# Four norms whose 1/rms is applied behind the next product, in a two-layer streaming trunk

## The chip, the cores and the metric

The kernel runs on one core of a Trainium2 chip. The metric is the device time of one launch in microseconds (us), the median of several runs. All times below are in us unless marked otherwise, and positions in the trace are counted from the start of the profiled span.

## What is computed

Two layers, each of which adds three things to a residual x of 256 tokens by 1024 channels, every one behind an RMS norm of its own:

```python
def rms_norm(x, g):
    y = x * rsqrt(mean(x * x, -1) + EPS)
    return y * g

for l in range(2):
    x = x + mixer_block(rms_norm(x, mix_norm_g[l]), ...)                    # ends in y @ w_out
    x = x + memory_cross_attention(rms_norm(x, xattn_norm_g[l]), mem_k, mem_v, w_q[l], w_o[l])
    h = rms_norm(x, ffn_norm_g[l])
    if l == 0:
        x = x + swiglu(h, w_gu_dense, w_down_dense)                         # D_FF 2816
    else:
        x = x + moe_swiglu(h, w_router, w_gu_moe, w_down_moe)               # 8 experts of 3584, 2 a token
return rms_norm(x, final_norm_g)
```

The attention has 4 heads of 256 over 256 memory tokens: softmax of (h @ w_q) times mem_k over 16, times mem_v, @ w_o. swiglu is (silu(gate) * up) @ w_down. Everything is fp32.

## The kernel before

It is written by engine, and every wait is a semaphore put in by hand; an engine works through its own list in the order of the code.

**Products.** An fp32 operand is split into a high and a low part (hi and lo, both of a format that TensorE multiplies at full rate), and a product is three matmuls: hi x hi, hi x lo, lo x hi. The weights come in pieces of 1 MB (128 x 2048), by SyncE's queue, into 7 buffers `raw`. For each piece ACT writes `w_hi` (L350, `hi_upto`), DVE writes `w_lo` = raw - w_hi (L355, `lo_upto`), into one of 3 pairs of buffers; a high split waits until the product three pieces back is done (`used`). So splits may run two pieces ahead (AHEAD), and where in ACT's and DVE's lists a split stands decides what waits behind it.

**Stages.** Per layer: the mixer's input product (9 pieces; before the first one the memory's keys and values), pooling and convolutions, the output product `wout` (4 pieces, L1476-1478), a norm, `wq` (4 pieces of 48 matmuls, each 256 columns wide, L1360-1362), attention, `wo` (4 pieces of 24 matmuls, each 512 wide, L1372-1374), a norm, and then in layer 0 the dense FFN, in layer 1 the router and the MoE. The dense FFN has 11 blocks j of a gate and an up piece (48 matmuls each, L1360-1362) and a down piece (24, L1582-1584), the down of block j one block later. ACT takes the silu out of PSUM (L773), DVE multiplies it with up (L1181, `f_a`), ACT and DVE split the result into `f_hi` (L778) and `f_lo` (L1184), which are the stationary tiles of down. The MoE runs 42 pieces per expert; tokens are gathered by one-hot matmuls (L1632, L1633) from `tok_hi` (ACT, L784) and `tok_lo` (DVE, L1222).

**A norm** between two products: DVE adds the product to the residual `res` as the two halves c of 512 channels are done, two token tiles t each (L1114 behind wout, where the group norm's factor goes in as well; L925, L926 behind wo); ACT squares token tile 0 (L531), DVE tile 1 (L882); DVE adds the sums (L894), ACT takes the root (L534), DVE the reciprocal (L896) and writes xn = res * rstd * gain, four tiles (L904). TensorE transposes xn in 16 tiles of 128 x 128 (L1341), four for each half and token tile, ACT writes `act_hi` (L540) and DVE `act_lo` (L914), and the next product begins.
Norms are numbered: 0 and 1 are layer 0's mixer and the memory, 2 and 3 layer 0's attention and FFN, 4 layer 1's mixer, 5 and 6 its attention and MoE, 7 the last. The four of the change are 2, 3, 5 and 6.

## Time and profile before

| | us |
|---|---|
| runs: median (lowest, highest) of 3 | 1623.79 (1620.0, 1624.55) |
| the profiled execution | 1622.62 |
| its span in the trace | 1620.8 |
| TensorE busy | 1532.5, 95% |
| DVE busy | 1258.4, 78% |
| ACT busy | 1008.1, 62% |
| POOL busy | 66.8, 4% |
| granted clock of TensorE, mean of the span | 0.972 |

How the rows below are read. PE is TensorE's matmul side, DVE is VectorE, ACT ScalarE, POOL GpSimd; L1360 is line 1360 of the kernel. A timeline row has the start, the duration, the engine, line and operation, what is written and read (out<-in), the shapes, how many are merged in the row, and in brackets the idle time ahead of it and what ended that. Matmuls overlap: the time that one takes in a row of them is the distance of two starts, not the duration. A row of the table of stretches has the stretch from:to, its length, then for PE, its weight loads (PEld), DVE, ACT and POOL the busy time and in brackets the number of instructions, then the granted clock of TensorE as a share of 2.4 GHz (0.50 is 1.2 GHz), the mean busy share of the DMA engines and GB/s. A row of the groups by line has the line, engine, operation, out<-in, shapes, count, then busy us and the mean ns of one, then the idle time before them and what ended it.

### The profile page before, as it was taken

To read this page: it belongs to the slowest core of one execution; us is meant where nothing else is said; L and a number is where in the kernel's file an instruction comes from. 1 tells how busy PE (TensorE), PEld (TensorE's weight loads), DVE (VectorE), ACT (ScalarE), POOL (GpSimd) and SP (SyncE) were. 2 spreads that over 40 slices of the span, in tenths; PEclk is the share of its full clock that TensorE was granted. 3 is DMA by queue.
4 is the path that set the end of the run, shared out by engine and by line. 5 is a ranking of instruction groups with operands and counts; after the bars stand their busy time and mean duration, and the time that the engine had idled before them with its cause. 6 is when DMAs were issued, how large, how long until landed. Compare 5 with 4: busy or idle time off the path is not lost.

```text
span 1620.8 us, 21289 instructions
## 1 busy us (share of the span) xinstructions
PE 1532.5 (95%) x8017; PEld 1317.8 (81%) x8017; DVE 1258.4 (78%) x1012; ACT 1008.1 (62%) x862; POOL 66.8 (4%) x88
## 2 busy tenths in 40 slices
PE   6897989999899797999999999999999999999993
PEld 6896879999798686888888888888888888888883
DVE  5987564444659645888988888888888888888886
ACT  5344444333454444777777777777777777777774
POOL 3200003000020001000000000000000000000000
PEclk9998999999999897999999999999999999999997
DMA  9643439955443334899999999999999999999993
GB/s 348 219 158 121 139 127 326 337 182 183 156 156 105 117 105 169 333 375 359 397 388 355 396 387 353 395 378 365 394 376 366 394 372 374 395 369 375 395 371 140
DMA packets 211361, 476.06 MB, mean 294 GB/s; under 512 B 8082, under 2 KB 32835, under 8 KB 211313
## 3 DMA queue, kind: packets, MB, share of 16 engines
q1 hardware_dynamic: 203568, 448.82, 76.5%
q0 software_dynamic: 6304, 21.26, 3.9%
q10 hardware_dynamic: 1440, 5.31, 0.8%
q8 instruction: 33, 0.54, 0.1%
q14 instruction: 16, 0.12, 0.0%
HBM read 454.92 MB, written 20.45 MB: 293 GB/s over the span
## 4 chain that ended last, share of the span: by engine, by line
issue 60%; PE 32%; DVE 5%; ACT 1%; DMA 1%; POOL 0%; POOLq 0%; SPq 0%; DVEq 0%; ACTq 0%
PE bank L1360 6%; PE bank L1361 6%; PE bank L1362 6%; DVE z L984 1%; PE bank L1372 1%; PE bank L1374 1%; PE bank L1373 1%; DVE w_lo L355 1%; PE bank L1341 1%; PE bank L1583 1%; PE bank L1582 1%; PE bank L1584 1%; PE bank L1455 1%; PE bank L1519 1%; PE bank L1535 1%
## 5 line engine op out<-in xcount | busy, mean ns | idle before, releaser
L355 DVE TENSOR_TENSOR w_lo<-raw,w_hi 128x2048 fp32r<-128x2048 f32 (+1 forms) x422 | 960.7, 2287 | 265.9 <-ACT w_hi L350 265.9
L350 ACT ACTIVATE w_hi<-raw 128x2048 fp32r<-128x2048 f32 (+1 forms) x422 | 807.0, 1914 | 285.4 <-PE bank L1655 105.4
L1653 PE MATMUL bank<-w_hi,xe_hi 128*128 128x512 f32 x896 | 355.0, 396 | 1.2 <-DVE w_lo L355 1.0
L1655 PE MATMUL bank<-w_hi,xe_lo 128*128 128x512 f32 x896 | 350.2, 391 | 0.0
L1654 PE MATMUL bank<-w_lo,xe_hi 128*128 128x512 f32 x896 | 349.7, 390 | 0.0
L1360 PE MATMUL bank<-act_hi,w_hi 128*128 128x256 f32 x816 | 235.6, 289 | 8.2 <-issue 4.2
L1361 PE MATMUL bank<-act_lo,w_hi 128*128 128x256 f32 x816 | 233.8, 287 | 0.0
L1362 PE MATMUL bank<-act_hi,w_lo 128*128 128x256 f32 x816 | 233.7, 286 | 0.0
L1653 PEld LDWEIGHTS bank<-w_hi,xe_hi 128*128 128x128 f32 x896 | 168.9, 188 | 37.7 <-DVE w_lo L355 4.1
L1655 PEld LDWEIGHTS bank<-w_hi,xe_lo 128*128 128x128 f32 x896 | 168.5, 188 | 36.0
L1654 PEld LDWEIGHTS bank<-w_lo,xe_hi 128*128 128x128 f32 x896 | 168.9, 188 | 33.7
L1678 PE MATMUL bank<-w_hi,a_hi 128*128 128x512 f32 x448 | 175.7, 392 | 0.0
L1680 PE MATMUL bank<-w_hi,a_lo 128*128 128x512 f32 x448 | 174.5, 389 | 0.0
L1679 PE MATMUL bank<-w_lo,a_hi 128*128 128x512 f32 x448 | 174.4, 389 | 0.0
L1360 PEld LDWEIGHTS bank<-act_hi,w_hi 128*128 128x128 f32 x816 | 159.8, 196 | 10.1 <-issue 4.8
L1361 PEld LDWEIGHTS bank<-act_lo,w_hi 128*128 128x128 f32 x816 | 159.8, 196 | 0.5
L1362 PEld LDWEIGHTS bank<-act_hi,w_lo 128*128 128x128 f32 x816 | 159.6, 196 | 0.0
L1680 PEld LDWEIGHTS bank<-w_hi,a_lo 128*128 128x128 f32 x448 | 84.1, 188 | 17.6
L1679 PEld LDWEIGHTS bank<-w_lo,a_hi 128*128 128x128 f32 x448 | 84.1, 188 | 17.0
L1678 PEld LDWEIGHTS bank<-w_hi,a_hi 128*128 128x128 f32 x448 | 84.1, 188 | 16.9
L984 DVE SCALAR_TENSOR_TENSOR z<-hpad,par,z 128x256 f32<-128x256 f32 x138 | 66.6, 545 | 0.4
L812 ACT ACTIVATE sil<-bank 128x512 f32<-128x512 f32 x56 | 33.4, 596 | 39.4 <-PE bank L1655 39.4
(248 smaller groups left out, 1249.2 us busy)
## 6 DMA issues: line engine op xcount, KB each, us to landing
raw<-in_w_gu_moe_dram SPq DMA_DIRECT2D x227, 1024.0 KB, 7.4
raw<-in_w_down_moe_dram SPq DMA_DIRECT2D x112, 1024.0 KB, 7.4
raw<-in_w_gu_dense_dram SPq DMA_DIRECT2D x22, 1024.0 KB, 5.1
raw<-in_w_in_dram SPq DMA_DIRECT2D x16, 1024.0 KB, 8.6
raw<-in_w_down_dense_dram SPq DMA_DIRECT2D x11, 1024.0 KB, 4.9
x_sorted<-stat POOLq DMA_DIRECT2D x17, 512.0 KB, 12.5
raw<-in_w_mem_kv_dram SPq DMA_DIRECT2D x8, 1024.0 KB, 6.7
raw<-in_w_out_dram SPq DMA_DIRECT2D x8, 1024.0 KB, 4.8
```

The lines of the kernel that those rows point to most:

```text
L350: nc.scalar.activation(w_hi[q % SPLIT][:, 0:n], raw[q % RAW][:, 0:n], ACT.Copy).then_inc(hi_done, 1)
L355: nc.vector.tensor_tensor(w_lo[q % SPLIT][:, 0:n], raw[q % RAW][:, 0:n], w_hi[q % SPLIT][:, 0:n].bitcast(F32), ALU.subtract).then_inc(lo_d ...
L984: ins = nc.vector.scalar_tensor_tensor(out=acc, in0=src, scalar=w, in1=acc, op0=ALU.mult, op1=ALU.add)
L1360: mm(dst, hi[:, k, cols], act_hi[:, k0 + k, :], start=begin, stop=False, skip_group_check=True)
L1361: mm(dst, hi[:, k, cols], act_lo[:, k0 + k, :], start=False, stop=False, skip_group_check=True)
L1362: ins = mm(dst, lo[:, k, cols], act_hi[:, k0 + k, :], start=False, stop=end, skip_group_check=True)
L1653: mm(dst, xe_hi[:, kk, :], hi[:, k, :], start=kk == 0, stop=False)
L1654: mm(dst, xe_hi[:, kk, :], lo[:, k, :], start=False, stop=False)
L1655: ins = mm(dst, xe_lo[:, kk, :], hi[:, k, :], start=False, stop=kk == KD - 1)
L1678: mm(bank[4 + o][:, :], ah, hi[:, k, w], start=begin, stop=False)
L1679: mm(bank[4 + o][:, :], ah, lo[:, k, w], start=False, stop=False)
L1680: ins = mm(bank[4 + o][:, :], al, hi[:, k, w], start=False, stop=end)
```

## The change

For norms 2, 3, 5 and 6, xn becomes res * gain alone (DVE, 512 columns a tile), written ahead of the sums, the root and the reciprocal. The factor 1/rms of a token is applied later:

- attention: as a scale per partition of the Exp that takes the scores out of PSUM, and in the maxima that it subtracts;
- dense FFN: the factors go on a diagonal, are summed over the partitions by one matmul with ones, copied out by ACT (`rstd_all`), and DVE multiplies gate and up by them; silu then runs in place in SBUF, and one more DVE multiply makes `f_a`;
- router: the ranking is made from logits without the factor, the Exp gets it as a scale, and ACT scales xn before `tok_hi`.

All squares are ACT's, written to `stat`. Half 0 of xn (two token tiles, 8 transposes) is transposed inside the last wout or wo piece, ahead of that piece's last tile. Half 1 is transposed after two of four column blocks of the first wq piece; in the FFN after half of gate 0, which is therefore made in two halves; at the router, its first token tile ahead of it and its second after four of the eight blocks. Weight splits move later: the one for the last piece that would run ahead goes behind the first steps of the norm, the FFN's third behind `rstd_all`, two of the MoE's behind `tok_hi` on ACT and behind the picks and the gather on DVE. The router's weights are split before the norm, not after. Three unused tiles and a wider `small` are put between others, so that `rows`, `par`, `stat`, `z` and with them `f_sil`, `f_a`, `f_hi` and `f_lo` begin at multiples of 64 bytes; they began 32 bytes behind one. `act_hi`, `act_lo`, `w_hi`, `w_lo` and the MoE's `xe_*` and `a_*` already did.

```diff
+LEAN = (2, 3, 5, 6)
...
         cst = sb("cst", [P, C_ALL])
+        sb("to_64_bytes_cst", [P, 8])
         rows = sb("rows", [P, 3, P])
         par = sb("par", [P, NROW + 2 * NCW])
+        sb("to_64_bytes_par", [P, 8])
         pool_bd = sb("pool_bd", [P, 2 * NPOOL, P])
         wr = sb("wr", [P, KD, E])
-        small = sb("small", [P, 64])
+        small = sb("small", [P, 80])
...
+        sb("to_next_64_bytes", [P, 8], scope=dense)
         stat = sb("stat", [P, 8, S], scope=dense)
         zeros = stat[:, 7, 0:P]
+        squares = [stat[:, 2 * t:2 * t + 2, :].rearrange("p b s -> p (b s)") for t in range(NT)]
+        rstd_diag, rstd_all = stat[:, 4, :], stat[:, 5, :]
...
-                hi_upto(q0 + N_SQ - 1 + AHEAD)
+                hi_upto(q0 + N_SQ - 2 + AHEAD)
...
+                hi_upto(q0 + N_SQ - 1 + AHEAD)
+                for c in range(2):
+                    for t in range(NT):
+                        tile_squares(norm_i, n0 + 2, c, t)
+                    norm_split(norm_i, (c,))
+                root(norm_i)
...
-                                                   scale=1.0 / 16, bias=top_neg[:, i:i + 1],
+                                                   scale=rstd16[:, t:t + 1], bias=top_neg[:, i:i + 1],
...
                 if layer == 0:
 
                     q0, n0 = BASE[0]["ffn"]
                     preload(ACT.Silu)
+                    act.wait_ge(r_sum, 1)
+                    nc.scalar.activation(rstd_all, bank[4][:, 0:S], ACT.Copy).then_inc(r_all, 1)
                     for j in range(NF):
                         g = q0 + ffn_piece("gate", j)
                         hi_upto(g + AHEAD)
-                        act.wait_ge(used, g + 1)
-                        if j >= 2:
-                            act.wait_ge(f_prod, j - 1)
-                        nc.scalar.activation(f_sil[j % 2][:, :], pair[j % 2][0][:, :], ACT.Silu).then_inc(f_silu, 1)
+                        act.wait_ge(f_gate, j + 1)
+                        nc.scalar.activation(f_sil[j % 2][:, :], f_sil[j % 2][:, :], ACT.Silu).then_inc(f_silu, 1)
                         hi_upto(g + 1 + AHEAD)
...
-            act.wait_ge(s_wr, 16)
-            nc.scalar.activation(wr_hi[:, :, :], wr[:, :, :], ACT.Copy).then_inc(wr_split, 1)
+            act.wait_ge(norm_r, len(LEAN))
+            for t in range(NT):
+                nc.scalar.activation(xn[:, t, :], xn[:, t, :], ACT.Copy, scale=rstd[:, t:t + 1]).then_inc(tok_scaled, 1)
+            act.wait_ge(tok_scaled, NT)
+            nc.scalar.activation(tok_hi[:, :, :], xn[:, :, :], ACT.Copy).then_inc(tok_split, 1)
             hi_upto(MOE0 + AHEAD_E - 1)
-            nc.scalar.activation(tok_hi[:, :, :], xn[:, :, :], ACT.Copy).then_inc(tok_split, 1)
             preload(ACT.Exp)
             act.wait_ge(margins, 1)
-            nc.scalar.activation(ex[:, :, :], diff[:, :, :], ACT.Exp).then_inc(r_exp, 1)
+            for t in range(NT):
+                ins = nc.scalar.activation(ex[:, t, :], diff[:, t, :], ACT.Exp, scale=rstd[:, t:t + 1])
+            ins.then_inc(r_exp, 1)
...
+            def gained(n, c, t):
+
+                cols = slice(c * 512, (c + 1) * 512)
+                nc.vector.tensor_tensor(xn[:, t, cols], res[:, t, cols], gain[:, cols], ALU.mult).then_inc(norm_x, 1)
+
...
-                lo_upto(q0 + N_SQ - 1 + AHEAD)
+                lo_upto(q0 + N_SQ - 2 + AHEAD)
...
+                tile_of(norm_i, 0)
+                add_conf(0, 0).then_inc(res_added, 1)
+                first_gained(norm_i, 0)
+                dve.wait_ge(out_half, layer + 1)
+                add_conf(0, 1).then_inc(pair_free[m0 % 2], 1)
+                second_gained(norm_i, 0, m0)
+                tile_of(norm_i, 1)
+                add_conf(1, 0).then_inc(res_added, 1)
+                norm_split(norm_i, (0,))
+                dve.wait_ge(used, q0 + N_SQ)
+                add_conf(1, 1).then_inc(pair_free[m1 % 2], 1)
+                first_gained(norm_i, 1)
+                second_gained(norm_i, 1, m1)
+                lo_upto(q0 + N_SQ - 1 + AHEAD)
+                sums(norm_i)
+                norm_split(norm_i, (1,))
+                rooted(norm_i)
+                link(nc.vector.tensor_scalar(rstd16, rstd, 1.0 / 16, None, ALU.mult))
...
+                    for t in range(NT):
+                        ins = nc.vector.tensor_scalar(rstd_diag[:, t * P:(t + 1) * P], ident, rstd[:, t:t + 1], None, ALU.mult)
+                    ins.then_inc(r_diag, 1)
                     q0, n0 = BASE[0]["ffn"]
+                    on_both = rstd_all.rearrange("p (b s) -> p b s", b=1).broadcast_to([P, 2, S])
+
+                    def blocks(t):
+                        return t[:, :].rearrange("p (b s) -> p b s", b=2)
+
                     for j in range(NF):
+                        lo_upto(q0 + ffn_piece("gate", j) + AHEAD)
+                        dve.wait_ge(used, q0 + ffn_piece("gate", j) + 1)
+                        if j == 0:
+                            dve.wait_ge(r_all, 1)
+                        gate, up = (blocks(t) for t in pair[(j + 1) % 2])
+                        nc.vector.tensor_tensor(blocks(f_sil[j % 2]), gate, on_both, ALU.mult).then_inc(f_gate, 1)
                         lo_upto(q0 + ffn_piece("up", j) + AHEAD)
                         dve.wait_ge(used, q0 + ffn_piece("up", j) + 1)
-                        dve.wait_ge(f_silu, j + 1)
                         if j >= 2:
                             dve.wait_ge(f_ahi, j - 1)
-                        ins = nc.vector.tensor_tensor(f_a[j % 2][:, :], pair[j % 2][1][:, :], f_sil[j % 2][:, :], ALU.mult)
+                        link(nc.vector.tensor_tensor(blocks(f_a[j % 2]), up, on_both, ALU.mult))
+                        dve.wait_ge(f_silu, j + 1)
+                        ins = nc.vector.tensor_tensor(f_a[j % 2][:, :], f_a[j % 2][:, :], f_sil[j % 2][:, :], ALU.mult)
                         ins.then_inc(f_prod, 1)
...
-            dve.wait_ge(wr_split, 1)
-            nc.vector.tensor_tensor(wr_lo[:, :, :], wr[:, :, :], wr_hi[:, :, :].bitcast(F32),
-                                    ALU.subtract).then_inc(wr_split, 1)
-            lo_upto(MOE0 + AHEAD_E - 1)
...
+            lo_upto(MOE0 + AHEAD_E - 2)
...
             gather_lo(0)
+            lo_upto(MOE0 + AHEAD_E - 1)
...
+                            if between is not None and (c, t) == (1, 1):
+                                between()
...
-                out_rows(q0 + 3, 0, (6, 7), n0 + 2, last=True).then_inc(used, 1)
-
                 norm_i += 2 if layer == 0 else 1
-                norm_transpose(norm_i)
+                out_rows(q0 + 3, 0, (6, 7), n0 + 2, last=True,
+                         between=lambda: norm_transpose(norm_i, (0,))).then_inc(used, 1)
+
                 q0, n0 = BASE[layer]["wq"]
-                product(q0, n0, 1, "columns", norm_i)
+                free_pair(n0)
+                pe.wait_ge(norm_lo, 4 * norm_i + 2)
+                columns(q0, pair[n0 % 2], 0, 4, 4, True, False, lambda: norm_transpose(norm_i, (1,)))
+                pe.wait_ge(norm_lo, 4 * norm_i + 4)
+                columns(q0 + 1, pair[n0 % 2], 4, 4, 4, False, True)
...
-                tokens(q0 + 2, pair[n0 % 2], 4, False, True)
-                tokens(q0 + 3, pair[(n0 + 1) % 2], 4, False, True)
-                norm_transpose(norm_i)
-                pe.wait_ge(norm_lo, 4 * (norm_i + 1))
+                tokens(q0 + 2, pair[n0 % 2], 4, False, True, True)
+                tokens(q0 + 3, pair[(n0 + 1) % 2], 4, False, True, True, lambda: norm_transpose(norm_i, (0,)))
+                if layer:
+                    norm_transpose(norm_i, (1,), (0,))
+                pe.wait_ge(norm_lo, 4 * norm_i + 2)
...
-                    for j in range(NF):
+                    gate, up = ((bank_,) for bank_ in pair[1])
+                    half = (range(4), range(4, KD))
+                    columns(q0, gate, 0, KD, 2, True, True, ks=half[0], release=False)
+                    norm_transpose(norm_i, (1,))
+                    columns(q0 + 1, up, 0, KD, 2, True, True, ks=half[0], bs=(0,), release=False)
+                    pe.wait_ge(norm_lo, 4 * (norm_i + 1))
+                    columns(q0, gate, 0, KD, 2, True, True, ks=half[1])
+                    pe.wait_ge(r_diag, 1)
+                    nc.tensor.matmul(bank[4][:, 0:S], ones, rstd_diag, start=True, stop=True).then_inc(r_sum, 1)
+                    columns(q0 + 1, up, 0, KD, 2, True, True, ks=half[0], bs=(1,), release=False)
+                    columns(q0 + 1, up, 0, KD, 2, True, True, ks=half[1])
+                    for j in range(1, NF):
                         if j >= 2:
                             pe.wait_ge(f_prod, j - 1)
-                        columns(q0 + ffn_piece("gate", j), (pair[j % 2][0],), 0, KD, 2, True, True)
-                        columns(q0 + ffn_piece("up", j), (pair[j % 2][1],), 0, KD, 2, True, True)
-                        if j:
-                            down(j - 1)
+                        gate, up = ((bank_,) for bank_ in pair[(j + 1) % 2])
+                        columns(q0 + ffn_piece("gate", j), gate, 0, KD, 2, True, True)
+                        columns(q0 + ffn_piece("up", j), up, 0, KD, 2, True, True)
+                        if j == 1:
+                            pe.wait_ge(r_all, 1)
+                        down(j - 1)
...
+                if k == 4:
+                    norm_transpose(norm_i, (1,), (1,))
+                    pe.wait_ge(norm_lo, 4 * (norm_i + 1))
```

How the instructions stand at the places of which the prediction speaks. TensorE, end of the last wout piece and start of wq, layer 0; first before:

```order
L1476 MATMUL bank<-w_hi,act_hi 128x512
L1477 MATMUL bank<-w_lo,act_hi 128x512
L1478 MATMUL bank<-w_hi,act_lo 128x512
L1341 MATMUL bank<-cst,xn 128x128 x16
L1360 MATMUL bank<-act_hi,w_hi 128x256
L1361 MATMUL bank<-act_lo,w_hi 128x256
```

and now, at the start of that piece's last tile (L1618 to L1620 are wout, L1474 the transposes):

```order
L1620 MATMUL bank<-w_hi,act_lo 128x512
L1474 MATMUL bank<-cst,xn 128x128 x8
L1618 MATMUL bank<-w_hi,act_hi 128x512
L1619 MATMUL bank<-w_lo,act_hi 128x512
L1620 MATMUL bank<-w_hi,act_lo 128x512
```

Eight of the sixteen transposes moved ahead of the piece's last tile of six matmuls, and the other eight into wq, between its second and third block.

ACT, from the last weight splits of wo to the first blocks of the FFN; first before (L511 is a table load and its trigger, L531 squares, L534 the root, L540 act_hi):

```order
L350 ACTIVATE w_hi<-raw 128x2048 x3
L511 ACT_TABLE_LOAD
L511 ACTIVATE small<-small 128x1
L531 ACTIVATE xn,small<-res 128x512 x2
L534 ACTIVATE small<-small 128x2
L540 ACTIVATE act_hi<-bank 128x4x128 x4
L511 ACT_TABLE_LOAD
L511 ACTIVATE small<-small 128x1
L350 ACTIVATE w_hi<-raw 128x2048
L773 ACTIVATE f_sil<-bank 128x512
L350 ACTIVATE w_hi<-raw 128x2048
L778 ACTIVATE f_hi<-f_a 128x512
```

and now (L363 the weight splits, L561 squares, L568 act_hi, L550 the root, L817 `rstd_all`, L822 silu, L827 f_hi):

```order
L561 ACTIVATE stat,small<-res 128x512
L363 ACTIVATE w_hi<-raw 128x2048
L561 ACTIVATE stat,small<-res 128x512
L568 ACTIVATE act_hi<-bank 128x4x128 x2
L561 ACTIVATE stat,small<-res 128x512 x2
L568 ACTIVATE act_hi<-bank 128x4x128 x2
L550 ACTIVATE small<-small 128x2
L524 ACT_TABLE_LOAD
L524 ACTIVATE small<-small 128x1
L817 ACTIVATE stat<-bank 128x256
L363 ACTIVATE w_hi<-raw 128x2048
L822 ACTIVATE f_sil<-f_sil 128x512
```

The squares doubled, act_hi of half 0 came ahead of half 1's squares, and the split for gate 1 stands behind the copy of the factors.

DVE, from the norm's end to the gather at the router; first before:

```order
L914 TENSOR_TENSOR act_lo<-bank,act_hi 128x4x128 x4
L1197 TENSOR_TENSOR wr_lo<-wr,wr_hi 128x64
L355 TENSOR_TENSOR w_lo<-raw,w_hi 128x2048
L1201 COPY logit<-bank 8x256
L1204 MAX best<-bank 128x8 x2
```

and now (L998 act_lo, L980 the sums, L985 the reciprocal, L1332 the logits):

```order
L998 TENSOR_TENSOR act_lo<-bank,act_hi 128x4x128
L980 TENSOR_TENSOR small<-small 128x2
L985 RECIPROCAL small<-small 128x2
L998 TENSOR_TENSOR act_lo<-bank,act_hi 128x4x128
L1332 COPY logit<-bank 8x256
L1335 MAX best<-bank 128x8 x2
```

The weight split and that of the router's weights left this place: the one goes behind the picks, the other ahead of the norm.

## Rows read from the trace of the kernel before

**Rows 1.** Table of stretches, whole core: from:to, length, busy by engine, clock, DMA.
```profile
169.00:172.40 3.40, 3.40 (x17) 3.19 (x17) 3.17 (x5) 1.79 (x3) 0.54 (x1) 0.56 0.00 0
172.40:190.00 17.60, 17.60 (x146) 17.57 (x147) 7.28 (x5) 8.70 (x9) 0.00 (x0) 1.00 0.45 150
243.20:247.00 3.80, 3.80 (x18) 3.80 (x19) 1.27 (x1) 2.49 (x3) 3.80 (x6) 0.50 0.97 296
260.00:430.00 170.00, 170.00 (x1184) 158.61 (x1183) 82.78 (x51) 67.83 (x51) 8.70 (x10) 1.00 0.72 241
642.50:646.50 4.00, 4.00 (x12) 3.15 (x12) 0.69 (x1) 0.60 (x1) 0.00 (x0) 0.51 0.48 187
700.00:819.00 119.00, 118.77 (x542) 98.04 (x541) 104.69 (x59) 89.20 (x60) 0.00 (x0) 1.00 1.02 377
```

**Rows 2.** Timeline of TensorE, last wout piece to wq, layer 0.
```profile
159.50 0.48 PE L1476 MATMUL bank<-w_hi,act_hi 128*128 128x512 f32 x1
...
164.81 0.39 PE L1478 MATMUL bank<-w_hi,act_lo 128*128 128x512 f32 x1
...
168.95 3.43 PE L1341 MATMUL bank<-cst,xn 128*128 128x128 f32 x16 [3.75 <-DVE xn L904]
...
172.38 0.35 PE L1360 MATMUL bank<-act_hi,w_hi 128*128 128x256 f32 x1
```

**Rows 3.** Timeline of DVE at the same place: the four scaled tiles.
```profile
168.14 2.74 DVE L904 SCALAR_TENSOR_TENSOR xn<-res,small,gain 128x512 f32<-128x512 f32 x4
```

**Rows 4.** Timeline of TensorE, wout to wq, layer 1.
```profile
547.72 0.39 PE L1478 MATMUL bank<-w_hi,act_lo 128*128 128x512 f32 x1
...
555.28 0.55 PE L1360 MATMUL bank<-act_hi,w_hi 128*128 128x256 f32 x1
```

**Rows 5.** Timeline of TensorE, last wo piece to the FFN; last row gate 2.
```profile
228.85 0.39 PE L1372 MATMUL bank<-w_hi,act_hi 128*128 128x512 f32 x1
...
234.06 0.39 PE L1374 MATMUL bank<-w_hi,act_lo 128*128 128x512 f32 x1
...
243.16 0.58 PE L1360 MATMUL bank<-act_hi,w_hi 128*128 128x256 f32 x1 [1.41 <-DVE act_lo L914]
...
273.59 0.28 PE L1360 MATMUL bank<-act_hi,w_hi 128*128 128x256 f32 x1
```

**Rows 6.** Timeline of ACT at the FFN's start: the split for gate 1.
```profile
243.80 1.89 ACT L350 ACTIVATE w_hi<-raw 128x2048 fp32r<-128x2048 f32 x1
```

**Rows 7.** Groups by line from 260 to 430, DVE and ACT.
```profile
L355 DVE TENSOR_TENSOR w_lo<-raw,w_hi 128x2048 fp32r<-128x2048 f32 x31 | 71.1, 2293 | 71.0 <-ACT w_hi L350 71.0
...
L350 ACT ACTIVATE w_hi<-raw 128x2048 fp32r<-128x2048 f32 x30 | 57.2, 1907 | 24.9 <-PE bank L1584 24.9
...
L1181 DVE TENSOR_TENSOR f_a<-bank,f_sil 128x512 f32<-128x512 f32 x10 | 6.9, 691 | 10.4 <-PE bank L1362 10.4
...
L778 ACT ACTIVATE f_hi<-f_a 128x512 fp32r<-128x512 f32 x10 | 6.3, 631 | 40.8 <-DVE f_a L1181 40.8
...
L773 ACT ACTIVATE f_sil<-bank 128x512 f32<-128x512 f32 x10 | 6.0, 597 | 36.5 <-PE bank L1362 36.5
```

**Rows 8.** Timeline of TensorE, one down piece; the second row starts the next gate.
```profile
302.20 0.39 PE L1582 MATMUL bank<-w_hi,f_hi 128*128 128x512 f32 x1
...
307.79 0.28 PE L1360 MATMUL bank<-act_hi,w_hi 128*128 128x256 f32 x1
```

**Rows 9.** Timeline of TensorE, last wo product, router, gather, first MoE product.
```profile
617.99 0.39 PE L1374 MATMUL bank<-w_hi,act_lo 128*128 128x512 f32 x1
...
627.12 0.28 PE L1601 MATMUL bank<-act_hi,wr_hi 128*8 128x256 f32 x1 [1.63 <-DVE wr_lo L1197]
...
635.68 0.45 PE L1632 MATMUL bank<-pick,tok_hi 128*128 128x128 f32 x1 [1.06 <-DVE pick L1232]
...
642.54 0.73 PE L1653 MATMUL bank<-w_hi,xe_hi 128*128 128x512 f32 x1
```

**Rows 10.** Timelines at the router: tok_lo on DVE, tok_hi on ACT.
```profile
632.46 2.28 DVE L1222 TENSOR_TENSOR tok_lo<-xn,tok_hi 128x2048 fp32r<-128x2048 f32 x1
...
627.96 1.91 ACT L784 ACTIVATE tok_hi<-xn 128x2048 fp32r<-128x2048 f32 x1
```

More of the change, by code:

```diff
@@ L92 @@
 MOE0 = BASE[1]["end"][0]
+LEAN = (2, 3, 5, 6)
+SQUARED = {n: sum(4 if m in LEAN else 2 for m in range(n)) for n in range(8)}
 NE_PIECE = 6 * CE
@@ L532, in norm, with root, tile_squares, norm_split @@
                                          accum_out=part[:, 0, c:c + 1]).then_inc(squared, 1)
+                root(n)
+            def root(n):
                 act.wait_ge(norm_ss, n + 1)
                 nc.scalar.activation(sd, ss, ACT.Sqrt, scale=1.0 / D, bias=eps_col).then_inc(norm_sd, 1)
-            def norm_split(n):
-                for g in range(2):
-                    for t in range(NT):
+            def tile_squares(n, n0, c, t):
+                cols = slice(c * 512, (c + 1) * 512)
+                if t == 0:
+                    act.wait_ge(res_added, 2 * (n - 2) + c + 1)
+                else:
+                    act.wait_ge(pair_free[(n0 + c) % 2], (n0 + c) // 2 + 1)
+                if c:
+                    act.wait_ge(squared, SQUARED[n] + t + 1)
+                nc.scalar.activation(squares[t], res[:, t, cols], ACT.Square,
+                                     accum_out=part[:, t, c:c + 1]).then_inc(squared, 1)
+            def norm_split(n, halves=(0, 1), tiles=(0, 1)):
+                for g in halves:
+                    for t in tiles:
                         act.wait_ge(norm_t, 4 * n + 2 * g + t + 1)
@@ L906, in norm, with first_gained, second_gained, sums @@
                                                    op1=ALU.mult).then_inc(norm_x, 1)
-            def norm_split(n):
-                for g in range(2):
-                    for t in range(NT):
+            def gained(n, c, t):
+                cols = slice(c * 512, (c + 1) * 512)
+                nc.vector.tensor_tensor(xn[:, t, cols], res[:, t, cols], gain[:, cols], ALU.mult).then_inc(norm_x, 1)
+            def first_gained(n, c):
+                dve.wait_ge(s_gain, 16 * n)
+                dve.wait_ge(res_added, 2 * (n - 2) + c + 1)
+                gained(n, c, 0)
+            def second_gained(n, c, m):
+                dve.wait_ge(pair_free[m % 2], m // 2 + 1)
+                gained(n, c, 1)
+            def sums(n):
+                dve.wait_ge(squared, SQUARED[n] + 4)
+                nc.vector.tensor_tensor(ss, part[:, :, 0], part[:, :, 1], ALU.add).then_inc(norm_ss, 1)
+            def rooted(n):
+                dve.wait_ge(norm_sd, n + 1)
+                nc.vector.reciprocal(rstd, sd).then_inc(norm_r, 1)
+                dve.wait_ge(norm_r, LEAN.index(n) + 1)
+            def tile_of(n, c):
+                dve.wait_ge(tile_out, 2 * LEAN.index(n) + c + 1)
+            def norm_split(n, halves=(0, 1), tiles=(0, 1)):
+                for g in halves:
+                    for t in tiles:
                         i = 2 * g + t
@@ L1119, in _, with add_conf @@
-                dve.wait_ge(chain, last)
-                norm_i += 2 if layer == 0 else 1
-                norm(norm_i)
-                norm_split(norm_i)
+                def add_conf(c, t):
+                    cols = slice(c * 512, (c + 1) * 512)
+                    return nc.vector.scalar_tensor_tensor(out=res[:, t, cols], in0=pair[(n0 + 2 + c) % 2][t][:, :],
+                                                          scalar=group_rstd[:, t:t + 1], in1=res[:, t, cols],
+                                                          op0=ALU.mult, op1=ALU.add)
@@ L1333, in _, with norm_transpose @@
             mm = nc.tensor.matmul
-            def norm_transpose(n):
-                for g in range(2):
-                    for t in range(NT):
+            def norm_transpose(n, halves=(0, 1), tiles=(0, 1)):
+                for g in halves:
+                    for t in tiles:
                         pe.wait_ge(norm_x, 4 * n + 2 * g + t + 1)
@@ L1349, in take, with columns @@
                 return [w[q % SPLIT][:, 0:nk * n].rearrange("p (k n) -> p k n", k=nk) for w in (w_hi, w_lo)]
-            def columns(q, banks, k0, nk, nb, first, last):
+            def columns(q, banks, k0, nk, nb, first, last, after_block=None, ks=None, bs=None, release=True):
                 hi, lo = take(q, nk)
-                for b in range(nb):
+                for b in range(nb) if bs is None else bs:
                     dst = banks[b // 2][:, (b % 2) * S:(b % 2) * S + S]
                     cols = slice(b * P, (b + 1) * P)
-                    for k in range(nk):
+                    if b == 2 and after_block is not None:
+                        after_block()
+                    for k in range(nk) if ks is None else ks:
                         begin = first and k == 0 and b % 2 == 0
@@ L1363, in columns, with tokens @@
                                  skip_group_check=True)
-                ins.then_inc(used, 1)
-            def tokens(q, banks, k0, first, last):
+                if release:
+                    ins.then_inc(used, 1)
+            def tokens(q, banks, k0, first, last, mark=False, between=None):
                 hi, lo = take(q, 4)
@@ L1374, in tokens @@
                         ins = mm(banks[t][:, :], al, hi[:, k, :], start=False, stop=last and k == 3)
+                    if mark and t == 0:
+                        ins.then_inc(tile_out, 1)
+                        if between is not None:
+                            between()
                 ins.then_inc(used, 1)
@@ L1463, in _, with out_rows @@
                 q0, n0 = BASE[layer]["wout"]
-                def out_rows(q, at, blocks, n, first=False, last=False):
+                def out_rows(q, at, blocks, n, first=False, last=False, between=None):
                     hi, lo = take(q, 2)
@@ L1472, in out_rows @@
                         for t in range(NT):
+                            if between is not None and (c, t) == (1, 1):
+                                between()
                             dst = pair[(n + c) % 2][t][:, :]
```

109 lines of the change are left out of this document (74 added, 35 removed).

## The prediction

> **What bounds the kernel now.** I read the page's busy shares, then the table of stretches, then each engine's timeline at the four places that the change touches. TensorE has work in 95% of the span, so what counts is where it has none, or works slowly. The table shows both: in the dense FFN and in the MoE it is busy for the whole stretch at full clock, while between two products it does only transposes, at about half clock [rows 1]. The MoE is the last stage and repeats every 119 us, with TensorE busy for 118.77 [rows 1], so what is gained ahead of it passes through to the end, provided that the weights keep up: the DMA share there is about 1.
>
> Each of the four norms costs TensorE a pause, sixteen cold transposes and, at three of them, a cold start. At the first, wout's last product starts at 164.81, the transposes at 168.95 after 3.75 idle, and wq at 172.38 [rows 2]. In the pause DVE adds the residual, squares, waits for the root and writes four scaled tiles, 2.74 together, the largest single item [rows 3]. The other three have the same shape [rows 4, 5, 9].
>
> **The change part by part.** Times are those of the profiled execution (1622.62; its span is 1620.8). The median of the three runs lies 1.2 higher, which I add at the end.
>
> *First norm (layer 0, wout to wq).* The last piece is 24 products from 159.50, 0.227 each once running [rows 2]: four tiles of six. Half 0 needs only the first two, so its residual can be added from about 161.1 on, and its gained tiles, a multiply of 512 columns each (0.69, as L1181 [rows 7]), are there at 162.6 and 164.0. The group norm's factor, for which the adds wait, stands behind one weight split less on ACT and on DVE (1.91 and 2.29 [rows 7]), which the change moves later. Eight transposes at full clock, 0.107 each by half of 3.43/16 [rows 2], run inside the piece until 164.6, its last tile until 165.9; the halves of the split on ACT and DVE (0.60 and 0.69, as L773 and L1181 [rows 7]) end at 166.25. wq starts at 166.35, after 0.4 of idling. Half 1 is transposed after two of wq's column blocks (0.87 more on TensorE) and its split ends at about 172.3; the second wq piece wants it at 166.35 + 0.87 + 48 x 0.12 = 173.0, where 0.12 is that of 146 products in 17.6 [rows 1]. The weight split that moved runs on DVE from 168.4 to 170.7, beside wq; were that cover gone, its 2.29 would stand on the path. wq ends at 166.35 + 0.87 + 17.3 = 184.5 against 172.38 + 17.3 = 189.7: **-5.2**.
>
> *Second norm (layer 1, wout to wq).* From wout's last product, 547.72, to wq, 555.28 [rows 4], is 7.56 again (7.57 at the first). But here wq itself began at half clock, some 12 products at 0.21 instead of 0.12: 1.1. If that goes too: **-6.3**; if not, -5.2.
>
> *Third norm (wo to FFN).* The old path goes from wo's last start at 234.06 to gate 0 at 243.16 [rows 5], followed by 3.80 at half clock with 18 products where 32 fit [rows 1]: 1.7. Now wo ends at 235.16, with the transposes inside it; gate 0's first half follows until 238.1, then transposes, a quarter of up 0 until 240.4, a wait of 0.3 for half 1's split, the rest of gate 0 until 243.6, one product with the ones (0.22), and up 0 until 248.1. What comes next is late: on ACT the weight split for gate 1 now stands behind the table load, the sum on TensorE and its copy, and starts at 244.5, where it started at 243.80 [rows 6]; with 1.91 and 2.29 [rows 7] its low half ends at 248.7. Gate 1 stalls 0.6, down 0 then 0.35 and up 2 0.55, while the queues of ACT and DVE catch up. Gate 2 starts at 266.1, not at 273.59 [rows 5]; with the last stall **-6.9**. The stalls are the new wait in place of the old, and could be from 0 to twice the 1.5.
>
> In the steady FFN three DVE operations of 512 columns stand where one did. A block's round through ACT and DVE is three hi splits 5.7, two exposed lo splits 4.6, gate multiply 0.69, silu 0.60, up multiply 0.69, product 0.69 and f_hi 0.6 [rows 7]: 13.6, and some 0.5 of handovers. TensorE needs 96 x 0.12 + 24 x 0.233 = 17.1 a block, and lay idle nowhere in ten blocks [rows 1]. The new work costs nothing, with 2.9 to spare.
>
> *64 bytes.* One down, 24 products, takes 302.20 to 307.79 [rows 8], 0.233 each, whereas those of wo, of the same form, take 0.227 (228.85 to 234.06 in 23 steps [rows 5]). What differs is that f_hi and f_lo, the stationary tiles, start 32 bytes off a multiple of 64; they no longer do. At wo's rate it is 24 x 0.006 = 0.15 for each of ten downs: **-1.5**. No row of before shows one product at both addresses, so the other bound is 0; I take the rate of wo, the nearest row.
>
> The Trainium skill speaks against it: "SBUF — State Buffer", Specifications, gives SBUF lines of 16 bytes, of which 32 is already a multiple, so by it the padding would be worth nothing.
>
> *Fourth norm (wo to router to MoE).* wo's last product starts at 617.99, the router at 627.12, the gather at 635.68, the MoE at 642.54 [rows 9]. Now the router's first half starts at about 619.5, the last transposes follow, and its second half ends at 624.7. tok_lo came 2.5 behind the router's end (627.12 + 24 x 0.12 = 630.0; 632.46 [rows 10]), so 627.2. It needs tok_hi (1.91 [rows 10]), which on ACT now stands behind two scalings of xn (1.9 together, by tok_hi's width) but ends at 626.8. tok_lo's 2.28 end at 629.5, and the gather comes 0.9 behind as before, 630.4, where it was 635.68. It stays 32 cold products, and the MoE starts at 637.3: **-5.2**. The two weight splits queued behind tok_hi end at 630.6 on ACT; the second's low half, behind the gather's own split, ends at about 641, and the third MoE piece wants it at 644. POOL's scatter waits for rows that now stand behind one such split on DVE, and is still earlier than it was. Bounds: -2.6 if half is lost in ACT's queue, -7.2 if the MoE also starts warm (it ran at 0.51 from 642.5 to 646.5 [rows 1], 2 lost).
>
> Sum: -5.2 - 6.3 - 6.9 - 1.5 - 5.2 = -25.1; 1622.6 - 25.1 = 1597.5, and in terms of the median about **1598**.
>
> **The rivals.** (a) *Short pauses leave TensorE at half clock.* From 169 to 172.4 it did transposes at 0.56 and wq then ran at 1.00 at once, but the FFN started at 0.50 [rows 1]. If 3.8 us at half clock follow the transposes at three of the four places, 3 x 1.7 = 5.1 comes back: 1603. For it: three of four old starts were cold. Against it: the pauses that made them so shrink from 3.6 to 0.4.
>
> The Trainium skill, "TensorE: Matmul & The Clock Gate", Part 4, has it that transposes do not bring the full clock up; wq at 1.00 right behind transposes does not fit that.
>
> (b) *The address of the stationary tile doesn't set the rate*, and 0.006 a product has another reason, the split operands or the banks: 1598 + 1.5 = 1599.5.
>
> (c) *The fourth place gives half*: scalings, tok_hi, two splits and a table load in ACT's queue hold up the picks: 1598 + 2.6, about 1601.
>
> (d) *The FFN's round becomes the bound*: slower than before. The three multiplies read a broadcast tile; from 17.1 on the round sets the pace. To lose all, it must reach about 17.1 + 25/10 = 19.6; at 20 ten blocks cost 10 x 2.9 = 29 more: 1627. Each multiply would have to take 2.6, against 0.69 for L1181 and 2.29 for a split four times as wide [rows 7].
>
> (e) *The gain is swallowed.* If the weight stream and not TensorE sets the MoE's end (share 1.02 [rows 1]), an earlier start is spent waiting: 1620. Against it, the stream has room in the FFN (0.72 [rows 1]), and transfers start when buffers come free, so earlier too.
>
> **How the numbers follow.** The forecast has 0.63, (a) 0.15, (b) 0.07, (c) 0.07, (d) 0.04, (e) 0.04. The range goes from 1590 (no stalls at the FFN's start 1.5, a warm MoE 2, no idling before wq 0.8, and the lowest run of before lying 3.8 below its median) to 1608 ((a) 5.1, (c) 2.6 and doubled stalls 1.5, with (b) partly). About 0.3% (5 us) is what a measurement of this kernel can tell from no change. All cases but (d) and (e) are well below that: faster 0.92, same 0.04, slower 0.04.
>
> **What would show it.** TensorE idle under 0.6 between wout and wq, with wq at full clock at once; gate 0 directly behind wo; gate 2 near 266; ten FFN blocks of 17.0, with down at 0.227; the gather 5 earlier against wo's end; the MoE 25 earlier in all and as long as before. Wrong would be FFN blocks over 17.1 with w_lo or f_lo as TensorE's releaser, half clock behind the transposes, or a longer MoE.

## The result, and the profile after

The changed kernel takes 1617.07 us (median of 6 runs, 1616.08 to 1618.37), against 1622.74 for the kernel before (6 runs, 1620.0 to 1624.55): a ratio of 0.9964 with an interval of 0.9952 to 0.9975. It is faster by 5.7, where 1598 was forecast. The profiled execution has a span of 1615.7 (1620.8 before) and a mean clock of 0.982 (0.972).

The four norms gave what was forecast, within 1 us in all. The last stage, the MoE, whose products the change leaves as they were, took most of it back. The table is made of starts of TensorE instructions in the two traces, taken inside each place, so that what happens ahead of it doesn't count.

| place, from a first to a last product | before | now | difference | forecast |
|---|---|---|---|---|
| norm 2: last wout piece to wq's end | 159.50 to 189.60 | 160.04 to 185.01 | -5.13 | -5.2 |
| norm 5: the same in layer 1 | 542.38 to 573.57 | 529.70 to 554.64 | -6.25 | -6.3 |
| norm 3: second wo piece to gate 2 | 217.73 to 273.59 | 213.15 to 261.46 | -7.55 | -7.5 |
| the rest of the FFN, to the next norm's transposes | 273.59 to 437.43 | 261.46 to 425.44 | +0.14 | +0.55 - 1.5 |
| norm 6: second wo piece to the MoE | 601.66 to 642.54 | 582.78 to 617.99 | -5.67 | -5.2 |
| MoE, first to last product | 642.54 to 1595.68 | 617.99 to 1591.01 | **+19.88** | 0 |

The MoE begins 24.55 earlier (25.1 was the whole sum) and ends 4.67 earlier.

TensorE's timeline at the norms, the kernel after (columns as before): the first wout piece of norm 2's site and wq's start, the same in layer 1, then wo to gate 2, then the router to the MoE.

```profile
160.04 0.48 PE L1618 MATMUL bank<-w_hi,act_hi 128*128 128x512 f32 x1
...
166.42 0.40 PE L1620 MATMUL bank<-w_hi,act_lo 128*128 128x512 f32 x1
166.92 0.36 PE L1495 MATMUL bank<-act_hi,w_hi 128*128 128x256 f32 x1
...
529.70 0.48 PE L1618 MATMUL bank<-w_hi,act_hi 128*128 128x512 f32 x1
...
536.05 0.40 PE L1620 MATMUL bank<-w_hi,act_lo 128*128 128x512 f32 x1
536.54 0.35 PE L1495 MATMUL bank<-act_hi,w_hi 128*128 128x256 f32 x1
...
213.15 0.58 PE L1508 MATMUL bank<-w_hi,act_hi 128*128 128x512 f32 x1
...
226.95 1.03 PE L1474 MATMUL bank<-cst,xn 128*128 128x128 f32 x8
...
233.43 1.04 PE L1474 MATMUL bank<-cst,xn 128*128 128x128 f32 x8
...
244.22 0.39 PE L1495 MATMUL bank<-act_hi,w_hi 128*128 128x256 f32 x1 [0.29 <-DVE w_lo L368]
...
261.46 0.28 PE L1495 MATMUL bank<-act_hi,w_hi 128*128 128x256 f32 x1
...
604.15 0.28 PE L1766 MATMUL bank<-act_hi,wr_hi 128*8 128x256 f32 x1 [1.53 <-DVE act_lo L998]
...
611.13 0.45 PE L1797 MATMUL bank<-pick,tok_hi 128*128 128x128 f32 x1 [1.87 <-DVE pick L1363]
...
617.99 0.73 PE L1818 MATMUL bank<-w_hi,xe_hi 128*128 128x512 f32 x1
```

What answers to [rows 2] and [rows 4]: from wout's last product to wq 0.50 and 0.49, of which one product is 0.23, where it was 7.57 and 7.56. To [rows 5]: transposes of 1.03 for eight stand inside wo and inside gate 0, and the only row there that names a wait is gate 1's, at 244.22, for a weight split. To [rows 9]: the router's second half waits 1.53 for act_lo, and the gather 1.87 for the picks.

The table of stretches, the kernel after (length, then busy time and count of PE, PEld, DVE, ACT and POOL, clock, DMA share, GB/s): wq in both layers, gate 0's first half, the start of the MoE and one stretch of it as long as that of [rows 1].

```profile
166.90:185.00 18.10, 18.08 (x151) 18.10 (x152) 11.19 (x12) 10.09 (x12) 0.54 (x1) 1.00 0.62 204
230.60:233.40 2.80, 2.80 (x25) 2.80 (x24) 2.14 (x4) 1.45 (x4) 0.41 (x1) 1.00 0.93 326
536.50:554.00 17.50, 17.46 (x146) 17.49 (x147) 10.59 (x12) 10.09 (x12) 0.57 (x1) 1.00 0.62 212
618.00:622.00 4.00, 4.00 (x14) 3.23 (x15) 2.89 (x2) 0.63 (x2) 1.88 (x2) 0.75 1.03 415
700.00:819.00 119.00, 118.97 (x530) 96.15 (x529) 102.84 (x58) 87.59 (x60) 0.00 (x0) 1.00 1.02 373
```

wq and gate 0 run at full clock at once in all three places. But in the same 119 us of the MoE, TensorE is as busy (118.97) and as fast (1.00) as before, and starts 530 matmuls where it started 542. It waits for nothing; each product takes longer.

Two products of the MoE twelve apart, in the kernel before:

```profile
750.05 0.39 PE L1653 MATMUL bank<-w_hi,xe_hi 128*128 128x512 f32 x1
...
752.77 0.39 PE L1678 MATMUL bank<-w_hi,a_hi 128*128 128x512 f32 x1
```

and two twelve apart, then one down piece with the gate after it, in the kernel after:

```profile
750.10 0.39 PE L1818 MATMUL bank<-w_hi,xe_hi 128*128 128x512 f32 x1
...
752.89 0.40 PE L1818 MATMUL bank<-w_hi,xe_hi 128*128 128x512 f32 x1
...
273.11 0.40 PE L1731 MATMUL bank<-w_hi,f_hi 128*128 128x512 f32 x1
...
278.71 0.28 PE L1495 MATMUL bank<-act_hi,w_hi 128*128 128x256 f32 x1
```

2.79 for twelve is 0.2325 each, where 2.72 was 0.227. Over the 4032 of the stage the 19.88 are 0.0049 on average. And the down piece takes 5.60, as it took 5.59 [rows 8]: the padding that should have brought it to 0.227 brought it nothing.

### The profile page after: what moved, and what is told of

Read it like the earlier page. It is cut to its first block, busy times and chain, and to the rows that moved or that the text cites. A ratio compares the mean times of both kernels' runs of the same rounds, so it can differ in the third digit from the quotient of the medians.

```text
span 1615.7 us, 21334 instructions
## 1 busy us (share of the span) xinstructions
PE 1544.6 (96%) x8019; PEld 1310.3 (81%) x8019; DVE 1268.5 (79%) x1022; ACT 1017.0 (63%) x880; POOL 66.8 (4%) x88
## 4 chain that ended last, share of the span: by engine, by line
issue 61%; PE 31%; DVE 5%; ACT 1%; DMA 1%; POOL 0%; POOLq 0%; SPq 0%; DVEq 0%; ACTq 0%
PE bank L1495 6%; PE bank L1497 5%; PE bank L1496 5%; DVE z L1057 1%; PE bank L1508 1%; PE bank L1510 1%; DVE w_lo L368 1%; PE bank L1509 1%; PE bank L1731 1%; PE bank L1733 1%; PE bank L1732 1%; PE bank L1595 1%; PE bank L1667 1%; PE bank L1683 1%; PE bank L1618 1%
## 5 line engine op out<-in xcount | busy, mean ns | idle before, releaser
L363 ACT ACTIVATE w_hi<-raw 128x2048 fp32r<-128x2048 f32 (+1 forms) x422 | 806.9, 1913 | 271.0 <-PE bank L1820 113.0
L1818 PE MATMUL bank<-w_hi,xe_hi 128*128 128x512 f32 x896 | 358.8, 400 | 0.0
L1820 PE MATMUL bank<-w_hi,xe_lo 128*128 128x512 f32 x896 | 354.2, 395 | 0.0
L1819 PE MATMUL bank<-w_lo,xe_hi 128*128 128x512 f32 x896 | 353.8, 395 | 0.0
```

What stands on the lines that cost most here:

```text
L363: nc.scalar.activation(w_hi[q % SPLIT][:, 0:n], raw[q % RAW][:, 0:n], ACT.Copy).then_inc(hi_done, 1)
L1818: mm(dst, xe_hi[:, kk, :], hi[:, k, :], start=kk == 0, stop=False)
L1819: mm(dst, xe_hi[:, kk, :], lo[:, k, :], start=False, stop=False)
L1820: ins = mm(dst, xe_lo[:, kk, :], hi[:, k, :], start=False, stop=kk == KD - 1)
```

## The experiments

With the norms as forecast, two theories stood. **P**: the padding moved xe and a, the MoE's stationary tiles, and their place sets the rate. The unused tiles and the wider `small` shift the MoE's tiles by 128 bytes, and f, which has the third unused tile ahead of it as well, by 160; xe and a began 128 bytes behind a multiple of 256 and now begin at one, f began at 32 and now begins at 192, and the weights' tiles, which lie ahead of the padding, stay at 128. **Q**: the new order of the splits leaves weights, ACT or DVE behind in the MoE.

| kernel | weights at | xe, a at | f at | MoE | time (runs) |
|---|---|---|---|---|---|
| before | 128 | 128 | 32 | 953.1 | 1622.74 (6) |
| after | 128 | 0 | 192 | 973.0 | 1617.07 (6) |
| e1 after, old addresses | 128 | 128 | 32 | 953.8 | 1598.59 (4) |
| e2 before, padding only | 128 | 0 | 192 | 974.6 | 1643.92 (4) |
| e3 e1 with f at 128 | 128 | 128 | 128 | 952.5 | 1596.81 (4) |
| e4 after, 128 bytes more | 128 | 128 | 64 | 952.5 | 1598.16 (4) |
| e5 e3, all moved | 0 | 0 | 0 | 952.6 | 1598.14 (1) |
| e10 e3, weights alone moved | 0 | 128 | 128 | 972.4 | 1616.94 (1) |
| e11 other distances | 0 | 0, 32 | 160 | 962.5 | 1606.97 (1) |

Places are bytes behind a multiple of 256, MoE is from its first to its last product. Beside the runs of e1 to e4 the kernel before took 1622.15, beside those of e5 and e10 1620.43, and beside e11 1623.73.

### e1: the changed kernel at the old addresses

```diff
-        sb("to_64_bytes_cst", [P, 8])
-        sb("to_64_bytes_par", [P, 8])
-        small = sb("small", [P, 80])
+        small = sb("small", [P, 64])
-        rstd16 = small[:, 64:66]
+        rstd16 = small[:, 62:64]
-        sb("to_next_64_bytes", [P, 8], scope=dense)
```

> The changed kernel without its padding: the two columns for rstd/16 take the last columns of small, and every tile stands at the address of before. Theory P (the place of the stationary tiles sets the rate of the MoE's products: 0.232 each in the changed kernel, 0.227 before, 973.0 against 953.1 for the stage): MoE back to 953, time 1617.1 - 19.9 = 1597; down products at 0.233 as before. Rival Q (the new order of the splits leaves the weights, or ACT and DVE, behind in the MoE): padding does nothing there, MoE stays at 973, time 1617 to 1619.

1598.59 (1597.9 to 1599.25), a ratio of 0.9852 (0.9836 to 0.9869) to the kernel before. MoE 953.8. The order of the change, without its padding, gives 23.6 (against 1622.15, the kernel before beside it), and Q falls.

### e2: the kernel before with the padding alone

```diff
+        sb("to_64_bytes_cst", [P, 8])
         rows = sb("rows", [P, 3, P])
...
+        sb("to_64_bytes_par", [P, 8])
         pool_bd = sb("pool_bd", [P, 2 * NPOOL, P])
...
-        small = sb("small", [P, 64])
+        small = sb("small", [P, 80])
...
+        sb("to_next_64_bytes", [P, 8], scope=dense)
         stat = sb("stat", [P, 8, S], scope=dense)
```

> The kernel before with the padding alone (three unused tiles, small 80 wide), no instruction moved. P: the MoE's products go from 0.227 to 0.232, the stage from 953 to 973, time 1622.7 + 19.9 = 1643, slower than before. Q: same as before, 1621 to 1623.

1643.92, a ratio of 1.0132 (1.0116 to 1.0149). No instruction moved, and it is slower by 21.8 than the 1622.15 beside it. The same stretch of the MoE (columns as above) in e1:

```profile
700.00:819.00 119.00, 118.76 (x541) 98.04 (x541) 104.70 (x59) 89.19 (x60) 0.00 (x0) 1.00 1.02 375
```

and in e2:

```profile
700.00:819.00 119.00, 118.98 (x530) 95.98 (x529) 102.25 (x58) 87.47 (x60) 0.00 (x0) 1.00 1.01 369
```

541 and 530 matmuls in 119 us at the same clock: the MoE is 21.4 longer than before, which is all but 0.4 of the loss, and it belongs to the addresses.

### e3: every stationary tile at the place of the weights

```diff
         spad = sb("spad", [P, NSC, SCTAPS - 1 + S], scope=dense)
+        sb("to_128_of_512", [P, 24], scope=dense)
         stat = sb("stat", [P, 8, S], scope=dense)
```
(on top of e1)

> As the first, with one unused tile of 96 bytes ahead of stat, so that f_hi and f_lo too begin 128 bytes behind a multiple of 512, as act_hi, xe and a do there and as the weights' tiles do. P: down products at 0.227 instead of 0.233, eleven of them, 1.5 less than the first: 1595.5. If only multiples of 64 counted: the same 0.227. Q: 1617. If the address of f doesn't matter: as the first, 1597.

1596.81 (1594.04 to 1598.11), ratio 0.9838 (0.9818 to 0.9858). Against e1 that is 1.8, less than the 4.1 by which e3's own runs differ, but the trace shows where it comes from: one down piece of e3 and the gate behind it.

```profile
271.60 0.40 PE L1729 MATMUL bank<-w_hi,f_hi 128*128 128x512 f32 x1
...
277.07 0.28 PE L1493 MATMUL bank<-act_hi,w_hi 128*128 128x256 f32 x1
```

5.47 instead of 5.59. From gate to gate a block of the FFN takes 16.98 here (277.07 to 294.05) and 17.10 in the kernels before and after. Ten downs, each to the gate behind it, take 54.69 in e3 and 56.02 in e1. So down does have 1.3 to gain from its address, near the 1.5 forecast, but at the place of the weights, not at any multiple of 64.

### e4: 128 bytes more

```diff
-        small = sb("small", [P, 80])
+        small = sb("small", [P, 112])
```

> The changed kernel with small wider by 128 bytes: xe and a at 384 behind a multiple of 512 (256 in the changed kernel, 128 before), f at 320. P, if places repeat every 256 bytes: MoE 953, time 1597. P, if every 512: the MoE stays slow, near 973, 1617. Q: 1617.

1598.16, MoE 952.5. xe and a stand 384 behind a multiple of 512, 256 away from their place in e1, and are as fast: places repeat every 256 bytes. f, at 64, makes products of 0.229 (mean of 254), between 0.227 and 0.233.

### e6 and e7: several pairs of places in one run

The three pairs of weight buffers take turns, piece by piece, so with the buffers at three places and the stationary tiles at two, each piece of twelve products shows a pair.

```diff
-        w_hi = [sb(f"w_hi{i}", [P, PIECE], F32R) for i in range(SPLIT)]
-        w_lo = [sb(f"w_lo{i}", [P, PIECE], F32R) for i in range(SPLIT)]
+        w_hi, w_lo = [], []
+        for i, gap in enumerate((16, 16, 32)):
+            w_hi.append(sb(f"w_hi{i}", [P, PIECE], F32R))
+            w_lo.append(sb(f"w_lo{i}", [P, PIECE], F32R))
+            sb(f"gap{i}", [P, gap])
...
+        sb("ahead_of_a", [P, 32], scope=moe)
         a_hi = [sb(f"a_hi{i}", [P, 512], F32R, scope=moe) for i in range(2)]
```
(on top of e3; e7 is on top of e1 with gaps of 8, 16 and 8, 32 columns ahead of kT and xe, and 48 ahead of a)

> The third kernel (all at 128) with the three pairs of weight buffers set at 128, 192 and 0 behind a multiple of 256 (pieces go round them in turn) and a at 0; xe, f and act stay at 128. Every MoE piece then shows one pair of places. Theory S (only the place of the stationary tile counts, 128 is good, 0 is bad): gate and up pieces 0.227 from all three buffers, down pieces 0.232 from all three. Theory R (the distance between the moving weights and the stationary tile counts, 0 is good): gate and up 0.227 from the buffer at 128 and more from those at 192 and 0; down pieces 0.227 from the buffer at 0 alone.

> As the last, with other places: weight buffers at 128, 160 and 224, xe at 128, a at 64, f at 32, act at 0. S: xe pieces 0.227 throughout; a 0.229 and f 0.233 throughout, as they were at 64 and 32 elsewhere; act 0.232. R: by distance, 0.227 for xe with the buffer at 128 alone; a at 64, f at 32 and act at 0 have no buffer at their own place, so none of them 0.227, unless other distances are good too.

The runs took 1612.43 (e6) and 1615.98 (e7).

Mean ns from start to start, over the seventh to eleventh product of each piece (40 to 495 of them, without the first pieces of the stage), by the place of the weights and of the stationary tile:

| stationary at | weights 128 | 160 | 192 | 224 | 0 |
|---|---|---|---|---|---|
| 128 (xe, e6) | 227.0 | | 228.8 | | 232.3 |
| 0 (a, e6) | 232.7 | | 233.7 | | 230.8 |
| 128 (xe, e7) | 227.5 | 233.3 | | 233.3 | |
| 64 (a, e7) | 228.4 | 233.8 | | 233.2 | |

S falls: with xe at 128 throughout, the rate changes with the weights' place. R wants 0.227 at a distance of 0, of the pair (128; 128), which has it, and of (0; 0), which has 230.8. So e6 told against both, unless a piece between pieces at other distances doesn't come to its own rate. Pieces at (128; 128) in e7 did need some six products for it. What twelve products can't tell, whole stages can, hence e5, e10 and e11.

### e5, e10 and e11: one distance for the whole stage

```diff
+        sb("ahead_of_weights", [P, 32])
         w_hi = [sb(f"w_hi{i}", [P, PIECE], F32R) for i in range(SPLIT)]
```
(e5, on top of e3; e10 has 32 unused columns ahead of `res` as well; e11 is e1 with this, 64 columns ahead of kT and xe, and 8 ahead of a)

> The third kernel with 128 unused bytes ahead of the weights' tiles: weights, act, xe, a and f all at 0 behind a multiple of 256, every distance as in the third. Theory R (the distance between weights and stationary tile counts): all of it runs at 0.227, MoE 953, time 1597. Theory B (both must stand at 128, which the pieces at (0; 0) of the kernel with three places suggest, 0.231, unless their neighbours disturbed them): MoE near 972, wo's products slow as well, time 1617 to 1619.

> The third kernel with the weights' tiles alone at 0, the stationary tiles at 128 as there. Theory S (only the stationary tile counts): MoE 953, time 1597. R and B: MoE 968 to 975, as pieces of this pair showed 0.232 in the kernel with three places, and wo, wout and down slow too: 1613 to 1620.

> As the first (old addresses), with 128 unused bytes ahead of the weights, 256 more ahead of xe and 32 ahead of a: weights at 0, xe at 0 of the next 256 (a distance of 256, as the pieces (0; 0) of the kernel with three places had), a at a distance of 224. Theory R with a period of 256: gate and up products 0.227, down products of the MoE about 0.233, a third of the stage, so MoE 953 + 1344 x 0.006 = 961 and a little more where pieces change, time 1606 to 1609. If the period is 512, or the pieces (0; 0) were slow of themselves: both slow, MoE 972, time 1617 to 1619.

The same stretch of the MoE in e5:

```profile
700.00:819.00 119.00, 118.77 (x541) 98.02 (x540) 104.78 (x58) 89.10 (x61) 0.00 (x0) 1.00 1.03 381
```

in e10:

```profile
700.00:819.00 119.00, 118.98 (x532) 96.56 (x531) 103.12 (x58) 87.45 (x60) 0.00 (x0) 1.00 1.01 371
```

and in e11:

```profile
700.00:819.00 119.00, 118.77 (x537) 97.15 (x536) 103.65 (x59) 88.38 (x60) 0.00 (x0) 1.00 1.01 375
```

e5: everything at 0 is as fast as everything at 128 (952.6, 1598.14), so theory B falls. e10: the weights alone moved, and the MoE is at 972.4 (1616.94), with wo's and the down products at 0.232 as well. With e2 and e3 that makes all four cases: weights and stationary tiles both at 128 or both at 0 are fast, and either one moved without the other is slow, so it is the distance between them. e11: xe at a distance of 256 runs at 0.227 and a, at 224, at 0.2337 (means as in the table above), MoE 962.5, time 1606.97, inside what R with a period of 256 had set. f stands there at 160, with the weights at 0, so again 96 away, and its three products repeat the rhythm of before: 232, 237 and 231 ns from start to start, before 231, 238 and 231. The pair (0; 0) of e6, slow between pieces at other distances, is fast when the whole stage has it; why a piece keeps something of its neighbours isn't settled.

### e8: the moved weight splits put back

```diff
-                hi_upto(q0 + N_SQ - 2 + AHEAD)
+                hi_upto(q0 + N_SQ - 1 + AHEAD)
                 preload(ACT.Sqrt)
...
-                lo_upto(q0 + N_SQ - 2 + AHEAD)
+                lo_upto(q0 + N_SQ - 1 + AHEAD)
                 a("rms_sd")
```
(on top of e3, both layers)

> The third kernel with the weight split ahead of the attention's norms put back where it was in both layers (ahead of the group norm's factor). If the move was needed: the factor comes 1.6 later, half 0's tiles too, TensorE waits about 1.4 inside the last wout piece of each layer: 1596.8 + 2.8 = 1599.6. If another wait covers it: 1596.8.

1599.77 (1598.52 to 1600.41), 3.0 more than e3. TensorE at norm 2, inside the last wout piece:

```profile
161.35 0.39 PE L1618 MATMUL bank<-w_hi,act_lo 128*128 128x512 f32 x1
162.28 0.66 PE L1472 MATMUL bank<-cst,xn 128*128 128x128 f32 x4 [0.54 <-DVE xn L962]
163.67 0.66 PE L1472 MATMUL bank<-cst,xn 128*128 128x128 f32 x4 [0.73 <-DVE xn L962]
164.08 0.48 PE L1616 MATMUL bank<-w_hi,act_hi 128*128 128x512 f32 x1
```

The eight transposes come in two runs of four, each after a wait for xn, and from the piece's first product to wq is 8.40 where it was 6.84 in e3 (8.47 and 6.88 in layer 1). The move of one split is worth 1.6 a norm, 3.15 in all: without it an eighth of the gain is gone.

### e9: the split for gate 1 ahead of the wait

```diff
                     preload(ACT.Silu)
+                    hi_upto(q0 + ffn_piece("gate", 0) + AHEAD)
                     act.wait_ge(r_sum, 1)
```
(on top of e3)

> The third kernel with ACT's split for gate 1 ahead of its wait for the summed factors. If that queue alone makes the stall ahead of gate 1 (0.57 in the trace): gate 1 follows up 0 at once and gate 2 starts 0.5 to 0.6 earlier, 1596.2. If ACT and DVE are behind anyway: the stall moves to down 0 or up 2 and gate 2 starts within 0.2 of where it did, 1596.8.

1596.65 (1595.07 to 1597.9) against 1596.81: the runs can't tell. The trace can: gate 1 follows up 0 without a wait, and from the second wo piece to gate 2 it is 47.59 instead of 48.19, so 0.60 earlier. The stall was ACT's queue alone, and didn't come back at down 0 or up 2. It is the fastest of all, by less than can be measured.

## Why the prediction was wrong

**Right: the norms, but for two stalls.** Norms 2 and 5: wq starts 6.88 and 6.84 behind the piece's first product, where 6.85 was worked out; half 1 and the moved split stayed beside wq. Norm 3: gate 2 at 266.04 in the time of before (261.46 + 217.73 - 213.15), where 266.1 stood; gate 1 came 0.57 behind up 0's last start, 0.45 more than one product (0.6 forecast). The two stalls behind it were over-sized: down 0's, 0.35, came out at 0.10 (gate 1 to down 0 is 11.60, without a stall 11.50), and up 2's, 0.55, at 0.14 (gate 2 to down 1 is 11.65, before 11.51). Norm 6: in the time of before the gather is at 630.01 and the MoE at 636.87, each 0.4 ahead of the forecast. The FFN's block stayed at 17.10 with two more DVE operations, so rival (d) had no part; nor had (a), since wq and gate 0 started at full clock, nor (c). The norms gave -24.5 by the places above (-5.13 - 6.25 - 7.55 + 0.14 - 5.67), 0.9 more than the -23.6 that their steps came to; e3, with their order and with f's gain, took 1596.81 where 1598 was worked out. That 1598 leaves out part of its own sum: 1597.5 and the 1.2 that were to be added at the end make 1598.7.

**Wrong.** The step that failed is the one on the padding, *64 bytes*: "What differs is that f_hi and f_lo, the stationary tiles, start 32 bytes off a multiple of 64; they no longer do." It priced the padding for f alone, at -1.5, and let the MoE be "as long as before". What differs between [rows 8] and [rows 5] is also the distance to the weights: act, fast, lies at their place modulo 256, and f lay 96 bytes before it. The padding moved f from 96 to 192 away, where it is as slow (0.233), and xe and a from 0 to 128 away, which costs 0.005 on each of 4032 products: 19.9. Nothing had been put down for them, because their addresses were multiples of 64 before and after. Rival (b) had half of it: the padding did nothing for f. Rival (e), that the gain is swallowed in the MoE, has the right place and the wrong cause, as TensorE never waited there for weights. That its time, 1620, came nearest is luck.

The Trainium skill's "SBUF — State Buffer", Specifications, with its lines of 16 bytes, was set against the padding's gain. By it neither 32 nor 128 bytes would matter; e2, where the padding alone cost 21.8 us, shows that here they do, so the measurement decides.

## What to carry to other kernels

An unused tile moves everything behind it: of a padding, list for every long product the addresses of both operands before and after, and take their distance, not each one's own alignment. Which distance is good has to be measured for each form of product, as the next section shows. A stage whose code isn't touched is not thereby untouched, and in a kernel that is bound by one engine its matmuls per stretch are the first thing to compare. And a reordering and a layout change that come together should be timed apart: here one was worth -24 and the other +20.

## What the runs showed of the hardware

For products of 128 x 128 by 512 columns, fp32 split in two, each with a stationary tile of its own, at full clock, the time from start to start depends on the distance of the moving operand's start from the stationary one's, in bytes, modulo 256. Whole stages: 0 (e1, e3, e5) and 256 (e4, e11) 226.7 to 227.3 ns; 128 (after, e2, e10) 232 to 234; 224 (e11) 233.7. Downs of the FFN: 64 (e4) 229, 96 (before) 233.4, 192 (after) 233.5. Pieces of e7, less sure because of their neighbours: 32 and 160, 233.3 and 233.2. Which engine was at work beside it made no difference to f's products: in the trace of before, three in a row take 233.3 each on average, whether DVE, ACT or both were busy for more than half of that time. The weight loads take 187 or 188 ns in nine of ten cases, before and after alike. What in the reading of the two operands makes the distance count was not tried, and stays open.

Products of 256 columns went the other way. In them the weights are the stationary operand and act the moving one. One gate and up piece of e10, with weights at 0 and act at 128, up to the down behind it:

```profile
278.77 0.28 PE L1495 MATMUL bank<-act_hi,w_hi 128*128 128x256 f32 x1
...
290.16 0.39 PE L1731 MATMUL bank<-w_hi,f_hi 128*128 128x512 f32 x1
```

That is 11.39, where e3, with both at 128, takes 11.51: 0.1187 a product instead of 0.1199, in each of the last eight blocks. So a distance of 0 is the best of those tried for 512 columns only; for 256, 128 was better by 1%, and why is open too.
